# A hybrid decoder step: the input projection's matrix loaded once, six key/value buffers in place of eight, prompt work placed anew

## Chip, core and metric

The kernel runs on one core of a Trainium2 chip: TensorE (PE), VectorE (DVE), ScalarE (ACT), GpSimd (POOL) and SyncE (SP), each with an instruction stream of its own, and 16 DMA engines that move data between memory and the on-chip buffers. The metric is the device time of one run in microseconds (us); the value of a kernel is the median of its runs.

## What is computed

One layer of a decoder, for a prompt of 512 rows and for 8 sequences ("samples") of 8 new rows each with 4096 past rows, D = 1024, all in float32:

```
mod = silu(c) @ w_ada + b_ada                    # 6 x 1024 shifts, scales, gates per sequence
h   = rmsnorm(x) * (1 + sc1) + sh1
u, q, k, v = split(h @ w_in)                     # four parts of 512 columns
q, k = rmsnorm per head (8 heads x 64)
y_pool = (trailing mean of u over 2/4/8/16 rows - u) @ w_pool * pool_scale
y_attn = attention                               # prompt: causal; samples: the best 3 of 16
                                                 # blocks of 256 past rows, and the new rows
x += gt1 * (concat(y_pool, y_attn) @ w_out)
x += gt2 * moe(rmsnorm(x) ...)                   # 32 experts, two per row, 1024 -> 512 -> 1024
```

`w_in` is 1024 x 2048, four units of 2 MB: the pooling columns (unit 0), queries, keys, values. Every unit is needed for the prompt (512 rows) and for the samples (64 rows).

## The kernel before

The program has no scheduler. Each engine's stream is written out by hand, in a block of its own (`block.sync`, `block.scalar`, ...), and streams meet at semaphores. Large loads are issued by SyncE in the order of its stream and wait there for the buffer they go into.

**Start.** SyncE loads the prompt's rows xP into `wbuf` (2 MB), the first four units of `w_ada` into slots 0 to 3 of `ring` (six slots of 2 MB) and units 0 and 1 of `w_in` into slots 4 and 5; units 2 and 3 follow into slots 2 and 3 when the modulation's parts have read these (L284). TensorE makes the norm's sums, the four modulation parts (L1215), then the samples' projection with all four units (L1239), turns it over (L1245) and makes the head sums of the samples' query and key norms (L1261).

**Pairs.** The samples' attention goes over four pairs of sequences (`pair_loads`, `pe_pair`, `act_pair`, `dve_pair`). A pair has 32 blocks of 1 MB, numbered through from 0 to 127 (`x` in the code): 16 of keys and 16 of values, each 4 pages of 256 KB. Blocks go round through eight buffers in `ring`, slots 0 to 3 (`kslot`, `vslot`); block x is asked for when block x - 8 has been used (`kv_used`). TensorE scores key blocks (L1285) into two banks in turn; VectorE takes each block's maximum with its bias (L872) and ScalarE its sum (L610), which frees the bank. Then VectorE picks the three best blocks (L882 to L895), ScalarE takes exponentials (L628), TensorE turns the probabilities (L1315) and multiplies value blocks (L1292).

**Work beside the blocks.** After each block, every engine calls a function with the block's number and does what tables name there. In pairs 0 and 1 (`project`, `projected_out`, `beside`) this is the prompt's projection in 16 tiles (i, m), unit i and column group m, eight matmuls each (L1389, L1392), placed by `z_at`; the other eight parts of the modulation (`late_at`, L1215; their columns L1343), whose units SyncE loads into slots 4 and 5 ahead of the blocks in `late_load`; head sums, roots and norms of the prompt's queries and keys (`sum_at`, `root_at`, `norm_at`); pooling (`pool_at`) and its linear map (`ypool_at`). Unit 0 is read from slot 4, where it still lies; units 1, 2 and 3 are loaded a second time into `wbuf` (L324, L333), after blocks 3, 31 and 46. In pairs 2 and 3 it is the prompt's attention (scores L1439, softmax in VectorE L945 to L953 and ScalarE L734, turning L1407, values L1424) and the output projection, whose lower half (`lower_at`, L1449) uses the first half of `w_out` and whose upper half (`mix_at`, L1458) the second. Between pair 1 and pair 2 ScalarE issues seven transfers: `w_out`'s first half, xP again, xS, the router's weights and bias, and the stores of the prompt's keys and values (L695 to L701). It issues `w_out`'s second half when the last of the 16 attention parts is done (L727).

**Then** come the routing and the experts: for each of 32 experts three loads of 2 MB go into six slots of `ring` (L344), two experts deep, and TensorE multiplies (L1557, L1578). At the end the experts' rows are gathered and added.

## Time and profile before

| | us |
|---|---|
| median of 3 runs (lowest, highest) | 1083.69 (1081.87, 1084.32) |
| the profiled execution | 1081.94 |
| its span, first to last instruction | 1080.1 |
| granted TensorE clock, mean | 0.954 |
| moved by DMA | 412.89 MB |
| busy: PE / DVE / ACT / POOL | 873.1 / 251.6 / 252.2 / 118.0 |
| idle of PE at the first upper output tile (L1458) | 6.62 |

The profile is one execution. Busy time is summed over instructions; a stage's busy time must be set beside the stage's length. In an order of time, a row gives the start, the length, the engine, the line, the operation with what it writes and reads, a count, and in brackets the idle time of that engine before it and who ended it; rows next to each other can be merged. f32 matmuls count twice in such a count (two passes). PEclk is the granted TensorE clock as a share of the full one.

### The profile page before, as it was taken

What the parts mean: (1) busy time and instruction counts of PE and PEld (TensorE: products, weight loads), DVE (VectorE), ACT (ScalarE), POOL (GpSimd) and SP (SyncE); (2) the same over time, 40 slices, a digit from 0 to 9 for tenths busy, and PEclk for the clock granted to TensorE, in tenths of its full rate; (3) what the DMA queues carried; (4) which work ended last, traced back from release to release, by engine and by line L of the source; (5) the groups of instructions that cost most, each with busy time, mean ns of one, the idle gap of its engine ahead of it and who ended that gap; (6) DMA issues with size and microseconds to landing.
All of it is one profiled execution on the core that took longest, in us unless ns stands there. A gap on an engine that the chain in (4) does not pass through costs nothing.

```text
span 1080.1 us, 18695 instructions
## 1 busy us (share of the span) xinstructions
PE 873.1 (81%) x6996; PEld 447.7 (41%) x6996; DVE 251.6 (23%) x668; ACT 252.2 (23%) x669; POOL 118.0 (11%) x184
## 2 busy tenths in 40 slices
PE   4679998979978899789849997877777777777774
PEld 2223365324543355236444454433444443344443
DVE  0430201053345445132470000000000000000108
ACT  3201232225234454233122111011101101110111
POOL 0000022000000000000612121111111111111110
PEclk9889999998989899899968999999999999999997
DMA  9999999999799999899987999999999999999976
GB/s 370 418 404 394 340 401 401 394 399 385 256 372 396 386 320 312 311 383 348 394 315 287 425 426 427 428 423 429 427 425 428 427 425 425 427 429 426 425 298 188
DMA packets 110145, 412.89 MB, mean 382 GB/s; under 512 B 16540, under 2 KB 21277, under 8 KB 94851
## 3 DMA queue, kind: packets, MB, share of 16 engines
q1 hardware_dynamic: 101026, 391.01, 91.4%
q10 hardware_dynamic: 3712, 11.82, 2.8%
q0 software_dynamic: 5344, 9.26, 2.3%
q8 instruction: 36, 0.59, 0.2%
q14 instruction: 27, 0.21, 0.1%
HBM read 399.89 MB, written 20.20 MB: 389 GB/s over the span
## 4 chain that ended last, share of the span: by engine, by line
PE 43%; DMA 39%; DVE 9%; issue 3%; ACT 3%; SPq 1%; ACTq 1%; POOL 0%; POOLq 0%; DVEq 0%
DMA ring<-in_w_up 33%; PE bank L1557 9%; PE bank L1389 7%; PE bank L1292 4%; PE bank L1285 4%; PE bank L1392 3%; PE bank L1458 3%; DMA ring<-in_w_ada 2%; PE bank L1449 2%; PE bank L1578 2%; DMA ring<-in_w_in 2%; DMA ring<-in_kT 1%; DVE vP L841 1%; DVE ring L945 1%; PE bank L1439 1%
## 5 line engine op out<-in xcount | busy, mean ns | idle before, releaser
L1557 PE MATMUL bank<-ring,big 128*64 128x256 f32 x2048 | 237.7, 386 | 71.3 <-DMA ring<-in_w_up 42.2
L1557 PEld LDWEIGHTS bank<-ring,big 128*64 128x64 f32 x2048 | 149.6, 139 | 171.4 <-DMA ring<-in_w_up 54.1
L1578 PE MATMUL bank<-ring,big 128*64 128x512 f32 x512 | 116.9, 598 | 15.2 <-ACT big L790 15.2
L788 ACT ACTIVATE big<-bank 128x256 f32<-128x256 f32 x32 | 12.3, 384 | 387.7 <-PE bank L1557 387.7
L1137 DVE TENSOR_TENSOR big<-big,bank 128x256 f32<-128x256 f32 x32 | 13.5, 421 | 297.3 <-ACT big L788 297.3
L1285 PE MATMUL bank<-ring,part 128*32 128x512 f32 x512 | 69.7, 647 | 11.9 <-ACT big L610 8.8
L1292 PE MATMUL bank<-ring,big 128*32 128x128 f32 x2048 | 67.4, 278 | 0.0
L1578 PEld LDWEIGHTS bank<-ring,big 128*64 128x64 f32 x512 | 34.2, 136 | 77.3 <-issue 54.6
L452 POOL DMA_INDIRECT big<-h2d,topi x35 | 36.9, 1053 | 263.5 <-PE bank L1544 260.9
L1292 PEld LDWEIGHTS bank<-ring,big 128*32 128x32 f32 x2048 | 54.2, 111 | 14.5 <-issue 12.2
L1389 PE MATMUL bank<-hP,wbuf 128*128 128x512 f32 x128 | 56.8, 597 | 1.8 <-ACT vP L586 1.8
L1141 DVE COPY big<-bank 128x512 f32<-128x512 f32 x32 | 22.1, 691 | 150.9 <-PE bank L1578 150.9
L610 ACT ACTIVATE big<-bank 128x256 f32<-128x256 f32 x64 | 23.9, 378 | 126.2 <-DVE bmax L872 126.1
L488 POOL DMA_INDIRECT y<-big,topi x31 | 31.8, 1025 | 138.9 <-DVE big L1141 138.9
L872 DVE CUSTOM_DVE_ANT_0 big<-bank,cst 128x256 f32<-128x256 f32 x64 | 24.5, 420 | 92.9 <-PE bank L1285 92.8
L1389 PEld LDWEIGHTS bank<-hP,wbuf 128*128 128x128 f32 x128 | 23.8, 190 | 33.8 <-issue 31.1
L1458 PE MATMUL bank<-hP,ring 128*128 128x512 f32 x64 | 31.2, 633 | 6.6 <-issue 6.6
L438 POOL TENSOR_SCALAR hP<-hP,modT 128x512 f32<-128x512 f32 x8 | 12.4, 1562 | 209.0 <-DVE hP L988 209.0
L628 ACT ACTIVATE big<-big,ebias 128x256 f32<-128x256 f32 x64 | 31.7, 499 | 7.6 <-DVE ebias L895 7.6
L1285 PEld LDWEIGHTS bank<-ring,part 128*32 128x32 f32 x512 | 13.3, 113 | 48.4 <-issue 44.4
L621 ACT ACTIVATE big<-bank 128x512 f32<-128x512 f32 x32 | 18.9, 591 | 57.6 <-PE bank L1315 57.6
L1449 PE MATMUL bank<-hP,ring 128*128 128x512 f32 x64 | 29.4, 602 | 2.7 <-DVE ring L945 2.4
(307 smaller groups left out, 918.5 us busy)
## 6 DMA issues: line engine op xcount, KB each, us to landing
ring<-in_kT SPq DMA_DIRECT2D x256, 256.0 KB, 8.6
ring<-in_v SPq DMA_DIRECT2D x256, 256.0 KB, 7.8
ring<-in_w_gate SPq DMA_DIRECT2D x32, 2048.0 KB, 27.4
ring<-in_w_up SPq DMA_DIRECT2D x32, 2048.0 KB, 27.5
ring<-in_w_down SPq DMA_DIRECT2D x32, 2048.0 KB, 27.3
ring<-in_w_ada SPq DMA_DIRECT2D x12, 2048.0 KB, 14.0
ring<-in_w_in SPq DMA_DIRECT2D x4, 2048.0 KB, 25.2
wbuf<-in_w_in SPq DMA_DIRECT2D x3, 2048.0 KB, 14.0
```

Source lines behind the costliest of these rows:

```text
L452: pool.indirect_dma_start(Xg[p], None, h2d, bass.IndirectOffsetOnAxis(gix[p][:, :], 0), bounds_check=2 * NT - 1, oob_is_err=False).then_in ...
L488: pool.indirect_dma_start(y2, bass.IndirectOffsetOnAxis(six[p][:, :], 0), Yo[p], None, bounds_check=4 * NT - 1, oob_is_err=False)\
L628: act.activation(L[:, BLK * n:BLK * (n + 1)], L[:, BLK * n:BLK * (n + 1)], ACT.Exp, bias=ebias[:, n:n + 1], accum_out=esum[:, n:n + 1]).th ...
L872: ins = dve.tensor_tensor_reduce(L[:, CH * c + BLK * n:CH * c + BLK * (n + 1)], B[c % 2][:, BLK * n:BLK * (n + 1)], C["jbias"], 1.0, FLOOR ...
L1285: last = pe.matmul(B[c % 2][32 * j:32 * j + 32, :], qst[:, i, j, :], kslot[(2 * c + i) % 8][:, :, j, :], start=i == 0, stop=i == 1)
L1292: last = pe.matmul(B[4][32 * j:32 * j + 32, 128 * i:128 * i + 128], p[:, 32 * j:32 * j + 32], rhs[:, 128 * j:128 * j + 128], start=first, ...
L1389: last = pe.matmul(zbank[m][:, :], zw[:, k, 128 * m:128 * m + 128], hP[:, k, :], start=k == 0, stop=k == KT - 1)
L1392: last = pe.matmul(zbank[m][:, :], hP[:, k, 128 * m:128 * m + 128], w2[:, k, :], start=k == 0, stop=k == KT - 1)
L1449: last = pe.matmul(B[5][:, :], wo[0][:, k, 128 * m:128 * m + 128], mP[:, k, :], start=k == 0, stop=k == 3)
L1458: last = pe.matmul(B[5 + m % 2][:, :], wo[1][:, k, 128 * m:128 * m + 128], mP[:, 4 + k, :], start=k == 0, stop=k == 3)
L1557: last = pe.matmul(B[1 + w][64 * f:64 * f + 64, 0:256], xv[:, c, h, :], wv[:, k, 256 * f:256 * f + 256], start=k == 0, stop=k == KT - 1)
L1578: last = pe.matmul(B[4 + p][64 * h:64 * h + 64, :], av[:, c, f, :], wv[:, k, 512 * h:512 * h + 512], start=k == 0, stop=k == FF // 128 - 1)
```

## The change

- **One load of w_in.** The second loads of units 1, 2 and 3 go. All prompt tiles read the slots into which the units were first loaded (`win_slot`: 4, 5, 2, 3).
- **Six buffers.** Keys and values go round through six buffers (`KVS`): four in slots 0 and 1 of `ring`, two in `wbuf` (free once xP has been read). From block 64 on the last two lie in slot 2. Block x is asked for when block x - 6 has been used.
- **Two tiles ahead.** Tile (0,0) runs ahead of the samples' projection, tile (0,1) in three pieces between the turning and the samples' two head sums; the score of the new keys moves from ahead of pair 0's first block to ahead of its fifth, so that only the query norm stands ahead of the first block.
- **Tables.** `z_at`, the modulation's tables, `pool_at`, `lower_at`, `mix_at` and others have new numbers. Some: tiles (1,0) to (1,3) move from after blocks 12, 15, 19, 23 to after 7, 11, 15, 20; (2,0) from 32 to 27; (3,0) from 47 to 44; the first upper output tile from 104 to 101.
- **Large transfers by SyncE.** The seven transfers and `w_out`'s second half leave ScalarE's stream and stand in SyncE's behind blocks 66, 67, 69, 72, 75 and 80. `w_out`'s second half goes to slot 3. The experts' slots are permuted, and expert 1's first load stands ahead of expert 0's.

```diff
+KVS = 6
-        kv_full = [sem(f"kv_full{i}") for i in range(8)]
+        kv_full = [sem(f"kv_full{i}") for i in range(KVS)]
-        kslot = [ring[:, i * 2048:(i + 1) * 2048].rearrange("p (g j s) -> p g j s", g=PPC, j=4) for i in range(8)]
-        wo = [ring[:, (4 + i) * U:(5 + i) * U].rearrange("p (k n) -> p k n", k=4) for i in range(2)]
+        win_slot = (4, 5, 2, 3)
+        def kv_region(x):
+            r_ = x % KVS
+            if r_ < 4 or x >= 4 * NCH * 2:
+                return ring[:, r_ * 2048:(r_ + 1) * 2048]
+            return wbuf[:, (r_ - 4) * 2048:(r_ - 3) * 2048]
+        wo = [ring[:, i * U:(i + 1) * U].rearrange("p (k n) -> p k n", k=4) for i in (4, 3)]
+        eslot = [[ring[:, i * U:(i + 1) * U] for i in three] for three in ((1, 2, 0), (5, 3, 4))]
...
-        w_in_load = {31: 2, 46: 3}
-        late_load = (2, 12, 16, 22, 27, 33, 38, 50)
+        late_load = (10, 19, 26, 28, 35, 37, 44, 55)
-        late_at = {3: 0, 13: 1, 18: 2, 23: 3, 28: 4, 34: 5, 39: 6, 52: 7}
+        late_at = {13: 0, 22: 1, 29: 2, 31: 3, 38: 4, 40: 5, 49: 6, 57: 7}
...
@@ SyncE @@
+                if j in (0, 2):
+                    sp.wait_ge(s["zP"], 4 if j == 0 else 8)
                 else:
+                    sp.wait_ge(s["ada_part"], 4 + late_before[j])
...
                     if x == 4:
-                        sp.wait_ge(s["zS"], 2)
+                        sp.wait_ge(s["h_scaled"], 1 + KT)
+                    if x == 64:
+                        sp.wait_ge(s["zP"], 12)
                     sp.wait_ge(s["kv_used"], x + 1)
...
-                    if x == 3:
-                        sp.wait_ge(s["h_scaled"], 1 + KT)
-                        sp.dma_start(wbuf[:, :], w_in[1]).then_inc(s["w2_full"], 16)
-                    if x in w_in_load:
-                        i = w_in_load[x]
-                        sp.wait_ge(s["zP"], 4 * i)
-                        sp.dma_start(wbuf[:, :], w_in[i]).then_inc(s["w2_full"], 16)
+                    if x == 66:
+                        sp.wait_ge(s["normed"], 10)
+                        sp.dma_start(ring[:, 4 * U:5 * U], d["w_out"][0]).then_inc(s["wo_full0"], 16)
+                    if x == 67:
+                        sp.dma_start(wbuf[:, :], d["xP"]).then_inc(s["x_back"], 16)
+                    if x == 69:
+                        sp.wait_ge(s["ypool_out"], 4)
+                        sp.dma_start(uxr[:, NT:NT + KT * NS], d["xS"]).then_inc(s["x_back"], 16)
...
+                    if x == 80:
+                        sp.dma_start(ring[:, 3 * U:4 * U], d["w_out"][1]).then_inc(s["wo_full1"], 16)
...
+            sp.wait_ge(s["p_stored"], 16)
+            sp.dma_start(eslot[1][0], wg[1]).then_inc(e_full[1][0], 16)
             for i, w in enumerate((wg, wu, wd)):
-                sp.wait_ge(s["kv_used"], 8 + 2 * NCH * NB - NCH + 2 * i + 2)
+                sp.wait_ge(s["kv_used"], 2 * NCH * NB + 2 * i + 2)
                 sp.dma_start(eslot[0][i], w[0]).then_inc(e_full[0][i], 16)
@@ tables @@
-        z_at = {1: (0, 0), 3: (0, 1), 6: (0, 2), 8: (0, 3), 12: (1, 0), 15: (1, 1), 19: (1, 2), 23: (1, 3),
+        z_at = {1: (0, 2), 4: (0, 3), 7: (1, 0), 11: (1, 1), 15: (1, 2), 20: (1, 3), 27: (2, 0), 34: (2, 1),
...
@@ ScalarE, VectorE @@
+            act.wait_ge(s["zP"], 1)
+            act.activation(uX[:, 0, HIST:HIST + NP], B[7][:, :], ACT.Copy).then_inc(s["zP_out"], 1)
...
-            head_norm(0)
-            head_norm(1)
             then(dve.memset(qst, 0.0))
             then(dve.memset(L[:, PAST:PAST + 128], 0.0))
-            dve.wait_ge(s["normed"], 2)
+            head_norm(0)
+            dve.wait_ge(s["normed"], 1)
@@ TensorE @@
+            def pool_tile(m, bank, k):
+                return pe.matmul(bank[:, :], slot[4][:, k, 128 * m:128 * m + 128], hP[:, k, :], start=k == 0, stop=k == KT - 1)
+            for k in range(KT):
+                pe.wait_ge(s["h_ready"], k + 1)
+                last = pool_tile(0, B[7], k)
+            last.then_inc(s["zP"], 1)
...
+                    if j == 4:
+                        pe.wait_ge(s["hroot"], 6)
                     if j == 6:
-                        pe.wait_ge(s["hroot"], 6)
...
-                        pe.wait_ge(s["w2_full"], 16 * i)
                         pe.wait_ge(s["zP_out"], 4 * i)
-                    zw = w2 if i else slot[4]
+                    zw = slot[win_slot[i]]
```

Three places of the order, as the two programs give it. First TensorE's stream from the samples' projection to pair 0's first key blocks, before (the projection is L1239, the turning L1245, the head sums L1261, the new keys' scores L1276, key blocks L1285, a prompt tile L1389):

```order
L1239 MATMUL bank5<-ring,hS 64x512 x16
L1239 MATMUL bank6<-ring,hS 64x512 x16
L1245 MATMUL bank0<-cst,big 128x128 x4
L1245 MATMUL bank1<-cst,big 128x128 x4
L1261 MATMUL bank3<-vP,cst 128x256 x2
L1276 MATMUL bank3<-kS,part 32x64 x8
L1285 MATMUL bank0<-ring,part 32x512 x8
L1389 MATMUL bank6<-hP,ring 128x512 x8
```

and now (the tile ahead of the pairs is L1257, projection L1269, turning L1275, head sums L1290, key blocks L1326):

```order
L1257 MATMUL bank7<-hP,ring 128x512 x8
L1269 MATMUL bank5<-ring,hS 64x512 x16
L1269 MATMUL bank6<-ring,hS 64x512 x16
L1275 MATMUL bank0<-cst,big 128x128 x4
L1275 MATMUL bank1<-cst,big 128x128 x4
L1257 MATMUL bank4<-hP,ring 128x512 x2
L1290 MATMUL bank3<-vP,cst 128x256
L1257 MATMUL bank4<-hP,ring 128x512 x2
L1290 MATMUL bank2<-vP,cst 128x256
L1257 MATMUL bank4<-hP,ring 128x512 x4
L1326 MATMUL bank0<-ring,part 32x512 x8
```

Tile (0,0) stands ahead of the projection, tile (0,1) in pieces of 2, 2 and 4 matmuls around the head sums, and the new keys' scores no longer stand ahead of the first key block. Second, TensorE's stream at the end of pair 1's key blocks, before (tile (3,0) is L1392, the turning of probabilities L1315):

```order
L1285 MATMUL bank1<-ring,part 32x512 x8
L1285 MATMUL bank0<-ring,part 32x512 x8
L1285 MATMUL bank1<-ring,part 32x512 x4
L1261 MATMUL bank5<-ring,cst 128x512
L1261 MATMUL bank7<-ring,cst 128x512
L1285 MATMUL bank1<-ring,part 32x512 x4
L1392 MATMUL bank6<-wbuf,hP 128x512 x8
L1315 MATMUL bank0<-cst,big 128x128 x4
```

and now (tile (3,0) is L1436, the turning L1357):

```order
L1326 MATMUL bank1<-ring,part 32x512 x8
L1326 MATMUL bank0<-ring,part 32x512 x4
L1436 MATMUL bank6<-ring,hP 128x512 x8
L1326 MATMUL bank0<-ring,part 32x512 x4
L1326 MATMUL bank1<-wbuf,part 32x512 x4
L1290 MATMUL bank5<-ring,cst 128x512
L1290 MATMUL bank7<-ring,cst 128x512
L1326 MATMUL bank1<-wbuf,part 32x512 x4
L1357 MATMUL bank0<-cst,big 128x128 x4
```

The tile moved from behind the last key blocks, right ahead of the turning, to three blocks earlier; behind the last key block the turning now stands without a tile. Third, ScalarE's stream from the end of pair 1 into pair 2, before (the last copies of pair 1 are L642 and L648, the exponential of the prompt's attention L734):

```order
L642 ACTIVATE big<-bank4,st 128x256
L648 ACTIVATE hS<-bank2 64x4x16 x2
L695 DMA ring<-in_w_out 128x4096
L696 DMA wbuf<-in_xP 128x4096
L697 DMA uxr<-in_xS 128x512
L698 DMA uxr<-in_w_route 128x512
L699 DMA uxr<-in_b_route 128x36
L700 DMA out_kT<-kP 128x4x512
L701 DMA out_v<-vP 128x4x512
L734 ACTIVATE ring,uxr<-ring,uxr 128x128 x2
L610 ACTIVATE big,gsum<-bank0 128x256 x2
```

and now (the same instructions are L673, L679, L751 and L641):

```order
L673 ACTIVATE big<-bank4,st 128x256
L679 ACTIVATE hS<-bank2 64x4x16 x2
L751 ACTIVATE ring,uxr<-ring,uxr 128x128 x2
L641 ACTIVATE big,gsum<-bank0 128x256 x2
L730 ACTIVATE ring<-bank7 128x128
L751 ACTIVATE ring,uxr<-ring,uxr 128x256 x2
```

The seven transfers are gone from between the two pairs.

## Rows read from the trace of the kernel before

**Rows 1.** Busy times by stage: stretch, length, busy of each engine, PEclk, DMA share, GB/s.

```profile
71.20:179.50 108.30, 107.56 (x946) 52.59 (x939) 16.05 (x77) 30.10 (x97) 15.09 (x15) 0.98 1.01 382
179.50:311.20 131.70, 117.43 (x943) 55.48 (x942) 42.02 (x71) 43.10 (x118) 0.52 (x1) 0.96 0.97 359
311.20:432.00 120.80, 101.84 (x1034) 51.35 (x1033) 61.33 (x187) 55.25 (x186) 0.00 (x0) 0.94 0.99 360
432.00:525.00 93.00, 80.39 (x845) 41.19 (x843) 26.56 (x77) 28.48 (x94) 6.33 (x5) 0.94 0.97 354
...
568.20:1048.00 479.80, 382.70 (x2738) 202.60 (x2740) 35.49 (x64) 60.36 (x112) 79.46 (x131) 0.99 0.98 413
```

**Rows 2.** DMA issues of the whole run: count, KB each, median us to landing.

```profile
ring<-in_kT SPq DMA_DIRECT2D x256, 256.0 KB, 8.6
...
wbuf<-in_w_in SPq DMA_DIRECT2D x3, 2048.0 KB, 14.0
```

**Rows 3.** Order of time, program's head: start, us, engine, line, operation, [idle <-releaser].

```profile
39.78 5.36 ACT L516 ACTIVATE hP<-hP,modT 128x512 f32<-128x512 f32 x8 [4.59 <-DVE hP L540]
...
42.94 9.48 PE L1239 MATMUL bank<-ring,hS 128*64 128x512 f32 x32 [6.54 <-DMA ring<-in_w_in]
...
53.32 7.09 PE L1239 MATMUL bank<-ring,hS 128*64 128x512 f32 x32 [0.89 <-DMA ring<-in_w_in]
...
70.92 3.69 PE L1285 MATMUL bank<-ring,part 128*32 128x512 f32 x16
```

**Rows 4.** Order of time, TensorE in pairs 0 and 1.

```profile
83.61 1.90 PE L1215 MATMUL bank<-ring,tblS 128*32 128x512 f32 x16
...
176.10 1.96 PE L1292 MATMUL bank<-ring,big 128*32 128x128 f32 x64
...
182.51 1.07 PE L1285 MATMUL bank<-ring,part 128*32 128x512 f32 x8 [2.61 <-DMA ring<-in_kT]
...
236.12 3.30 PE L1285 MATMUL bank<-ring,part 128*32 128x512 f32 x16 [3.27 <-ACT big L610]
...
244.91 1.93 PE L1285 MATMUL bank<-ring,part 128*32 128x512 f32 x8 [5.48 <-ACT big L610]
...
250.87 7.13 PE L1392 MATMUL bank<-wbuf,hP 128*128 128x512 f32 x16
...
257.84 1.04 PE L1315 MATMUL bank<-cst,big 128*128 128x128 f32 x8
```

**Rows 5.** Busy times: projection's first half, norms, a stretch of blocks alone.

```profile
41.00:48.00 7.00, 5.06 (x14) 1.68 (x16) 3.38 (x6) 4.14 (x7) 1.12 (x5) 0.51 1.03 432
60.00:71.00 11.00, 3.78 (x34) 1.94 (x36) 7.86 (x16) 1.67 (x4) 0.00 (x0) 0.72 1.03 406
470.00:480.00 10.00, 6.70 (x33) 2.12 (x32) 6.34 (x24) 3.16 (x13) 0.00 (x0) 1.00 1.05 387
```

**Rows 6.** Order of time, ScalarE's roots in pair 1.

```profile
219.26 1.27 ACT L586 ACTIVATE vP<-bank,cst 128x512 f32<-128x512 f32 x2
```

**Rows 7.** Order of time, start of pair 2: ScalarE's last bulk transfer, TensorE's wait.

```profile
314.32 5.07 ACTq L701 DMA_DIRECT2D out_v<-vP  x1
...
320.57 0.47 PE L1407 MATMUL bank<-cst,ring 128*128 128x128 f32 x1 [5.79 <-DVE ring L953]
```

**Rows 8.** DMA queues from 311 to 340 us (q10 ScalarE's, q1 SyncE's), and landing.

```profile
q10 hardware_dynamic: 1762, 6.81, 58.2%
q1 hardware_dynamic: 2708, 4.93, 45.3%
...
ring<-in_kT SPq DMA_DIRECT2D x24, 256.0 KB, 13.5
```

**Rows 9.** Order of time, pair 3: w_out's second half asked for, and its first uses.

```profile
441.84 0.36 ACTq L727 DMA_DIRECT2D ring<-in_w_out  x1
...
454.05 5.34 PE L1458 MATMUL bank<-hP,ring 128*128 128x512 f32 x8 [6.62 <-issue]
...
461.17 3.70 PE L1458 MATMUL bank<-hP,ring 128*128 128x512 f32 x8
```

More of the change, by code:

```diff
@@ L172, in build_kernel @@
         pst = uxr[:, 2800:2812]
-        w2 = wbuf[:, :].rearrange("p (k n) -> p k n", k=KT)
         h2tok = big[:, 0:TT * D].rearrange("p (t n) -> p t n", t=TT)
@@ L1246, in _ @@
                 last.then_inc(s["zS_turned"], 1)
+            for k in range(2):
+                pool_tile(1, B[4], k)
             pe.wait_ge(s["zS_out"], 4)
@@ L1258, in head_sum @@
                 if i in (4, 7):
-                    pe.wait_ge(s["ada_done"], 2 + 4 + (6 if i == 4 else 7))
+                    pe.wait_ge(s["ada_done"], 2 + 4 + (4 if i == 4 else 6))
                 pe.matmul(hbank[i][:, 0:w], C["heads"], hsq[i][:, 0:w], start=True, stop=True).then_inc(s["hsum"], 1)
             head_sum(0)
+            for k in range(2, 4):
+                pool_tile(1, B[4], k)
             head_sum(1)
+            for k in range(4, KT):
+                last = pool_tile(1, B[4], k)
+            last.then_inc(s["zP"], 1)
             def pe_pair(pr, point):
@@ L1273, in pe_pair, with new_scores @@
                     pe.wait_ge(s["p_stored"], 14)
-                for j in range(4):
-                    for i in range(2):
-                        last = pe.matmul(B[3][32 * j:32 * j + 32, 0:NS], qst[:, i, j, :], kS[:, j, :], start=i == 0, stop=i == 1)
-                last.then_inc(s["new_scored"], 1)
-                for c in range(NCH):
-                    for i in range(2):
-                        pe.wait_ge(kv_full[(2 * c + i) % 8], 16 * PPC * (4 * pr + c // 4 + 1))
+                def new_scores():
+                    for j in range(4):
+                        for i in range(2):
+                            last = pe.matmul(B[3][32 * j:32 * j + 32, 0:NS], qst[:, i, j, :], kS[:, j, :], start=i == 0, stop=i == 1)
+                    last.then_inc(s["new_scored"], 1)
+                if pr:
+                    new_scores()
+                for c in range(NCH):
+                    if c == 2 and pr == 0:
+                        pe.wait_ge(s["normed"], 2)
+                        new_scores()
+                    for i in range(2):
+                        x = 32 * pr + 2 * c + i
+                        pe.wait_ge(kv_full[x % KVS], 16 * PPC * (x // KVS + 1))
                         if i == 0:
@@ L1284, in pe_pair @@
                         for j in range(4):
-                            last = pe.matmul(B[c % 2][32 * j:32 * j + 32, :], qst[:, i, j, :], kslot[(2 * c + i) % 8][:, :, j, :],
+                            last = pe.matmul(B[c % 2][32 * j:32 * j + 32, :], qst[:, i, j, :], k_at(x)[:, :, j, :],
                                              start=i == 0, stop=i == 1)
@@ L1303, in chunk_values @@
                     for i in range(2):
-                        pe.wait_ge(kv_full[(2 * g + i) % 8], 16 * PPC * (4 * pr + 2 + g // 4 + 1))
+                        x = 32 * pr + 16 + 2 * g + i
+                        pe.wait_ge(kv_full[x % KVS], 16 * PPC * (x // KVS + 1))
                         for t in range(4):
-                            last = values(PT[g % 3][:, 128 * t:128 * t + 128], i, vslot[(2 * g + i) % 8][:, t, :], False, False)
+                            last = values(PT[g % 3][:, 128 * t:128 * t + 128], i, v_at(x)[:, t, :], False, False)
                         last.then_inc(s["kv_used"], 1)
@@ L1391, in project @@
                         else:
-                            last = pe.matmul(zbank[m][:, :], hP[:, k, 128 * m:128 * m + 128], w2[:, k, :],
+                            last = pe.matmul(zbank[m][:, :], hP[:, k, 128 * m:128 * m + 128], zw[:, k, :],
                                              start=k == 0, stop=k == KT - 1)
```

105 lines of the change are left out of this document (53 added, 52 removed).

## Prediction

> **What bounds the kernel now.** I read a table of busy times by stage first, then the order of time of TensorE and of the engines that it waits for. The reader is to see three regimes. From 568.2 to 1048.0 us, the experts, the transfers set the pace: TensorE is busy 382.7 of 479.8 us, and 413 GB/s move, the most of any stage [rows 1]. No line of this stage changes in what it does, so it keeps its length and moves as a block. The four pairs of sequences, 71.2 to about 525, are another matter. In pair 0 TensorE is busy 107.56 of 108.3 us while the transfers run at 382 GB/s: both are at their limits. In pair 1 it is 117.43 of 131.7, in pair 2 101.84 of 120.8, in pair 3 80.39 of 93 [rows 1]. The first thing to ask is therefore not what the saved bytes are worth, but what TensorE waits for in these stages.
>
> I make the sum against the profiled execution's 1081.94 us: a span of 1080.1 and 1.84 around it. The median of the runs, 1083.69, lies 1.75 above it. About 0.2% (2.2 us) is what a measurement of this kernel can tell from no change.
>
> **Bytes.** Three loads of 2048 KB into wbuf go [rows 2]: 6.29 MB, at pair 0's 382 GB/s 16.5 us of transfer time. TensorE does every multiplication that it did. The bytes pay only where a transfer is what it waits for, so they enter through the terms below and are not added.
>
> **Head of the program.** Prompt tile (0,0) now stands ahead of the samples' projection. Its operand is complete when ScalarE ends at 39.78 + 5.36 = 45.1 [rows 3]; a tile is 7.13 us [rows 4]. The projection's first half took 9.48 us against 7.09 for the second: TensorE had waited 6.54 us, and from 41 to 48 its granted clock was 0.51, the lower of its two levels [rows 3, 5]. The tile may run in that cold stretch and end between 46 (paced by ScalarE) and 49.7, and two halves of 7.1 put the projection's end at 60.4 to 63.9, where it was 60.4; I take 63. Tile (0,1) goes into the norms, where TensorE worked 3.78 of 11 us at a granted clock of 0.72 [rows 5]. The first key block no longer waits for the keys' norm. I set the first score at 72, where it was 70.9 (bounds 70 to 73): +1.1. It then finds a warm engine: the first two blocks took 3.69 against 1.07 for one later [rows 3, 4], 1.6 us back.
>
> **Pair 0.** By TensorE's work alone its last value block, which ended at 176.10 + 1.96 = 178.1 [rows 4], would end near 168.6: +1.1 start, -1.6 clock, -7.1 for one tile fewer (eight stood there, seven do now: two went ahead, one of pair 1 comes in), -1.9 for one part of the modulation fewer [rows 4]. The transfers do not allow that. A block is 1.05 MB, 2.71 us at the 387 GB/s of a stretch with blocks alone [rows 5]; a modulation load is 2.10 MB, 5.1 us at the 413 of the experts [rows 1]. With six buffers, the load that is issued ahead of block 10 waits until tile (0,3) has freed its slot: 72 + five blocks + two tiles = 91.6. From there to block 31 the queue carries 22 blocks (59.6 us) and four modulation loads (20.4): 171.6. With the landing, the block's own use and the modulation part behind it, some 4 us by estimate, pair 0 ends near 175.5. So TensorE, freed of two tiles, starves for some 7 us and the gain is 2.5. Bounds: 0 to 9.
>
> **Pair 1.** Its TensorE work falls by a tile (-7.1) and grows by a modulation part (+1.9). Its first key block waited 2.61 us, behind a reload of the matrix that is gone: -2.6 [rows 4]. Waits of 3.27 and 5.48 us stood where ScalarE released a bank late, because VectorE worked through four norms between two blocks' scores [rows 4]; tile (3,0) now stands among those blocks and fills them: -8.7. But that tile used to stand at the end of the key blocks, where it covered the choice of blocks and the first exponentials (250.87 to 257.84); nothing is left there: +6.9. The modulation part at block 38 waits for roots that a tile used to hide: VectorE and ScalarE need about 3 us after block 37, roots of 1.27 us the last of it [rows 6], and one block hides 1 of them: +2. Sum -7.6: -8. The queue needs 32 blocks and four loads, 107 us of about 123, so it does not decide here. Bounds -13 to -3.
>
> **Pair 2.** ScalarE issued seven bulk transfers ahead of its first exponential; the last of them held it 5.07 us, and TensorE stood 5.79 us at 320.57 [rows 7]. SyncE issues them now. That would be -5. But they now stand in one queue with the key blocks: 2.1 + 2.1 MB behind blocks 66 and 67, 0.5 behind 69, then two stores of 1.05. Counting on from the last values of pair 1, with each block asking for the release of the sixth before it, block 68 lands some 13 us into the pair and block 70 at 20. At the pair's mean of a block every 3.8 us (120.8 over 32, [rows 1]) they were due at 15 and 23, and its key blocks, without the pause ahead of the value blocks, run somewhat ahead of the mean. I take +2 (bounds -5 to +10).
>
> What the trace shows of two queues is that while ScalarE's moved, it took 58.2% of the engines' time and SyncE's 45.3%, and key pieces needed 13.5 us to land instead of 8.6 [rows 2, 8]. The Trainium skill, DMA: Bandwidth & Descriptors, section "Queues, rings and completion order", says that an engine serves the queues with work in turn, packet by packet, and one queue in its order; the trace agrees with the first half. By the second half a key block behind a bulk load can't pass it, which speaks against this part of the change; it is the rival below that ends at 1077.
>
> **Pair 3.** TensorE waited 6.62 us ahead of the first upper output tile, which began 12.2 us after ScalarE had asked for w_out's second half at 441.84, and then ran 5.34 against 3.70 for the next [rows 9]: it had cooled. The load now follows block 80 into a slot that is free long before: -8 (bounds -9 to -3, since six buffers may take some back). The queue needs 26 blocks, 70 us, for a pair of 85. The experts' first load is issued earlier, but what opens that stage is the routing chain behind pair 3, and the loads are there before it: 0.
>
> **Sum.** +1.1 and -1.6 are in pair 0's figure. -2.5 - 8 + 2 - 8 = -16.5. 1081.94 - 16.5 = 1065.4; I forecast 1065.
>
> **The rivals.**
> *Six buffers starve TensorE (slower).* A buffer's turn is landing (8.6 us, [rows 2]), a modulation load in front (5.1), and the tile and block that hold it (7.13 + 1.07): 21.9 us, over six buffers 3.65 per block. If every block of pairs 0 and 1 took that turn, 64 would need 234 us; with 17 for two choices and pair ends, pair 2 would start at 323 instead of 311.2: +11, and with +2 and -8 the run is 1087. It decides from a mean turn of about 21.6 us; eight buffers have room up to 29. Against it: most blocks meet neither a load nor a tile, and landing is 8.6 only when the queue is full. 7%.
> *The bulk loads hold up pair 2.* All of +10 there, and half of pair 3's 8 given back to late blocks: -10.5 + 10 - 4 = -4.5, 1077. For it: 6.8 MB (17.6 us) enter the queue with six blocks of reserve where there were eight. Against it: pair 2 uses a block every 3.8 us (120.8 over 32) and needs 2.71. 18%.
> *No starvation.* Pair 0 gains 9, pair 2 its 5, pair 1 and 3 as above: -30, 1052. For it: the landing is short when the queue is not full. 13%.
> *Nothing.* The tiles moved ahead come back as waits for blocks, everywhere: pairs 0 to 2 at -11 + 11, pair 3 given back: 1082. 3%.
>
> **How the numbers follow.** Forecast 59% (1058 to 1071 on its own), the others 7, 18, 13 and 3%. The range reaches from 1052, the case without starvation, to 1077, the bulk case; beyond lie some 15 to 20%. Faster by over 0.2%: 59 + 18 + 13 less a rest of 1, 0.89; within it 0.04; slower 0.07.
>
> **What would show it.** After the change: no load of the matrix into wbuf; TensorE busy through the norms; the first score near 72; waits for key and value blocks between blocks 20 and 31; pair 1's norm waits gone and a wait of about 7 us ahead of its first transposes; pair 2 starting near 300; no 5.8 us wait of TensorE at its start but waits for blocks 68 to 71; no wait at the first upper output tile; the experts 16 us earlier and as long. It is wrong if waits for blocks add up to more than 25 us in pairs 0 to 2, or if pair 2 begins before 294.

## The result, and the profile after

| | before | after |
|---|---|---|
| median of 6 runs each (lowest, highest), us | 1082.78 (1079.88, 1084.32) | 1073.28 (1071.21, 1076.53) |
| ratio of after to before, 95% interval | | 0.9921 [0.9901, 0.9941] |
| the profiled execution (its span), us | 1081.94 (1080.1) | 1076.53 (1074.7) |

The change makes the kernel 0.8% faster, 8 to 10 us. The forecast was 1065. The profiled execution of after is the longest of its six, so profile against profile shows 5.4 us of the gain.

Where the time went, by the starts of the stages (the first key block; the score of the new keys in pairs 1, 2 and 3; the first product behind pair 3; the first expert):

| us | pair 0 starts | pair 0 | pair 1 | pair 2 | pair 3 | routing | experts and end |
|---|---|---|---|---|---|---|---|
| before | 70.9 | 108.5 | 131.7 | 120.9 | 93.0 | 43.2 | 511.8 |
| after | 73.0 | 108.0 | 126.1 | 128.0 | 84.0 | 44.1 | 511.4 |
| difference | +2.1 | -0.5 | -5.6 | +7.1 | -9.0 | +0.9 | -0.4 |
| forecast | (+1.1) | -2.5 with the start | -8 | +2 | -8 | 0 | 0 |

Busy times by stage after the change, beside [rows 1]; columns: stretch, length, busy of PE, PEld, DVE, ACT, POOL with counts, PEclk, DMA share, GB/s:

```profile
72.97:181.01 108.04, 98.62 (x911) 48.44 (x910) 16.31 (x76) 29.44 (x95) 15.09 (x15) 0.97 0.98 361
181.01:307.14 126.13, 113.83 (x958) 55.84 (x957) 42.50 (x73) 43.29 (x119) 0.52 (x1) 0.96 0.94 341
307.14:435.13 127.99, 104.67 (x1035) 52.67 (x1034) 61.28 (x187) 55.51 (x186) 0.00 (x0) 0.91 0.98 357
435.13:519.17 84.04, 77.43 (x844) 39.28 (x843) 26.72 (x77) 28.73 (x95) 6.38 (x5) 1.00 1.00 363
563.30:1042.60 479.30, 380.79 (x2738) 202.33 (x2740) 35.50 (x64) 60.30 (x112) 79.47 (x131) 1.00 0.98 413
```

Pair 0, where TensorE was busy 107.56 of 108.3, now has 9.4 us of idle time in almost the same length. Pair 2 is the stage that became longer, and its mean granted clock fell from 0.94 to 0.91. The experts didn't change.

TensorE's own waits after the change, in order of time (start, us, engine, line, operation, idle time before it and who ended it):

```profile
157.41 1.37 PE L1333 MATMUL bank<-ring,big 128*32 128x128 f32 x32 [4.37 <-DMA ring<-in_v]
159.99 1.93 PE L1333 MATMUL bank<-ring,big 128*32 128x128 f32 x32 [1.21 <-DMA ring<-in_v]
161.85 8.62 PE L1433 MATMUL bank<-hP,ring 128*128 128x512 f32 x16
...
190.53 7.13 PE L1433 MATMUL bank<-hP,ring 128*128 128x512 f32 x16 [3.55 <-ACT vP L615]
...
249.65 2.10 PE L1357 MATMUL bank<-cst,big 128*128 128x128 f32 x8 [5.80 <-ACT big L659]
...
307.39 1.06 PE L1326 MATMUL bank<-ring,part 128*32 128x512 f32 x8
...
308.80 1.92 PE L1326 MATMUL bank<-ring,part 128*32 128x512 f32 x16
...
317.01 1.93 PE L1326 MATMUL bank<-ring,part 128*32 128x512 f32 x8 [4.70 <-DMA ring<-in_kT]
...
324.77 1.94 PE L1326 MATMUL bank<-ring,part 128*32 128x512 f32 x8 [5.42 <-DMA ring<-in_kT]
...
331.66 1.07 PE L1326 MATMUL bank<-ring,part 128*32 128x512 f32 x8 [1.10 <-DMA ring<-in_kT]
...
448.70 3.70 PE L1502 MATMUL bank<-hP,ring 128*128 128x512 f32 x8
```

The first two rows are starvation in pair 0, waits for a block that has not landed (8.17 us over four waits). The tile behind them took 8.62 us instead of 7.13: it began cold, that is at the lower clock level (the granted clock from 160 to 170 us was 0.76). The 190.53 row, a wait for the square roots of the prompt's norms ahead of tile (2,1), stands in no step of the forecast. Before the change the same tile waited 1.83 us for the same roots:

```profile
197.77 7.13 PE L1389 MATMUL bank<-hP,wbuf 128*128 128x512 f32 x16 [1.83 <-ACT vP L586]
```

The 249.65 row is the uncovered choice of blocks. The five rows from 307.39 are key blocks of pair 2: eight matmuls are one block, so they are block 64, blocks 65 and 66, and then 67, 68 and 70, which TensorE waited for (block 69, without a wait, is left out). The waits stand where before ScalarE's issuing held TensorE 5.79 us [rows 7]. The last row answers to [rows 9]: the first upper output tile neither waits nor runs cold.

The transfers show what the waits don't. Busy times in four slices from 60 to 100 us, before the change and then after it (last column GB/s):

```profile
60.00:70.00 10.00, 3.30 (x14) 1.43 (x12) 7.51 (x14) 1.67 (x4) 0.00 (x0) 0.74 1.02 402
70.00:80.00 10.00, 9.48 (x44) 3.78 (x45) 1.36 (x8) 0.84 (x4) 0.00 (x0) 0.74 1.03 392
80.00:90.00 10.00, 10.00 (x48) 3.67 (x47) 0.78 (x4) 2.09 (x7) 0.00 (x0) 1.00 1.06 389
90.00:100.00 10.00, 10.00 (x48) 4.07 (x47) 0.97 (x5) 1.44 (x5) 0.00 (x0) 1.00 1.03 406
```

```profile
60.00:70.00 10.00, 9.79 (x40) 4.46 (x37) 4.67 (x10) 1.55 (x4) 0.00 (x0) 1.00 0.82 303
70.00:80.00 10.00, 10.00 (x36) 3.81 (x35) 4.06 (x11) 1.55 (x6) 0.00 (x0) 1.00 0.56 166
80.00:90.00 10.00, 10.00 (x57) 3.88 (x56) 0.92 (x6) 1.44 (x5) 0.00 (x0) 1.00 0.78 265
90.00:100.00 10.00, 9.46 (x40) 3.44 (x39) 1.56 (x8) 2.16 (x9) 2.51 (x6) 1.00 0.74 272
```

TensorE is busier after the change, but the four rates add up to 583 GB/s less; over slices of 10 us that is 5.8 MB. Leaving out the reloads saved 6.3 MB in the whole run. The kept matrix holds four slots. The last of the six buffers is asked for by 60.0 us, from 68 to 74 us the transfers stand almost still, and then a buffer comes free only as TensorE scores a block, with tiles between the blocks. Slot 4 is free behind tile (0,3): SyncE asks for the first late modulation load at 92.02. From 100 to 210 us the transfers run at 387 to 408 GB/s.

### The profile page after: what moved, and what is told of

The parts are those of the page before. It is cut to its first block and busy times, and to the rows that moved or that the text cites. A ratio compares the mean times of both kernels' runs of the same rounds, so it can differ in the third digit from the quotient of the medians.

```text
span 1074.7 us, 18692 instructions
## 1 busy us (share of the span) xinstructions
PE 872.6 (81%) x6996; PEld 449.8 (42%) x6996; DVE 251.9 (23%) x668; ACT 252.9 (24%) x669; POOL 118.0 (11%) x184
## 5 line engine op out<-in xcount | busy, mean ns | idle before, releaser
L1160 DVE TENSOR_TENSOR big<-big,bank 128x256 f32<-128x256 f32 x32 | 13.5, 421 | 298.0 <-ACT big L805 298.0
L1433 PE MATMUL bank<-hP,ring 128*128 128x512 f32 x160 | 72.7, 608 | 4.1 <-ACT vP L615 3.5
L1326 PE MATMUL bank<-ring,part 128*32 128x512 f32 x432 | 56.9, 626 | 12.5 <-DMA ring<-in_kT 12.5
L1333 PE MATMUL bank<-ring,big 128*32 128x128 f32 x1728 | 58.6, 283 | 8.2 <-DMA ring<-in_v 8.2
L1164 DVE COPY big<-bank 128x512 f32<-128x512 f32 x32 | 22.1, 692 | 150.9 <-PE bank L1622 150.9
L1333 PEld LDWEIGHTS bank<-ring,big 128*32 128x32 f32 x1728 | 46.3, 113 | 20.7 <-issue 14.9
L1433 PEld LDWEIGHTS bank<-hP,ring 128*128 128x128 f32 x160 | 30.3, 194 | 44.6 <-issue 38.7
L641 ACT ACTIVATE big<-bank 128x256 f32<-128x256 f32 x64 | 23.9, 378 | 79.3 <-DVE bmax L895 79.2
L1493 PE MATMUL bank<-hP,ring 128*128 128x512 f32 x64 | 29.6, 605 | 2.8 <-DVE ring L968 2.4
L1357 PE MATMUL bank<-cst,big 128*128 128x128 f32 x128 | 21.4, 297 | 11.1 <-ACT big L659 11.1
L1502 PE MATMUL bank<-hP,ring 128*128 128x512 f32 x64 | 29.6, 605 | 0.0
```

Source lines behind the costliest of these rows:

```text
L641: ins = act.activation(unused[2 * (c % 4) + n], B[c % 2][:, BLK * n:BLK * (n + 1)], ACT.Copy, accum_out=gsum[:, 2 * c + n:2 * c + n + 1])
L1326: last = pe.matmul(B[c % 2][32 * j:32 * j + 32, :], qst[:, i, j, :], k_at(x)[:, :, j, :], start=i == 0, stop=i == 1)
L1333: last = pe.matmul(B[4][32 * j:32 * j + 32, 128 * i:128 * i + 128], p[:, 32 * j:32 * j + 32], rhs[:, 128 * j:128 * j + 128], start=first, ...
L1433: last = pe.matmul(zbank[m][:, :], zw[:, k, 128 * m:128 * m + 128], hP[:, k, :], start=k == 0, stop=k == KT - 1)
L1493: last = pe.matmul(B[5][:, :], wo[0][:, k, 128 * m:128 * m + 128], mP[:, k, :], start=k == 0, stop=k == 3)
L1502: last = pe.matmul(B[5 + m % 2][:, :], wo[1][:, k, 128 * m:128 * m + 128], mP[:, 4 + k, :], start=k == 0, stop=k == 3)
```

## The experiments

Twelve kernels ran, each against the kernel before on the same chip. Ratios are to before, with 95% intervals; the changed kernel itself stands at 0.9921. Lengths of pairs and waits are read from one profiled execution of each. The edits are given in short, and `...` marks what is left out.

**1. Is it the one queue that makes pair 2's blocks late?**

```
- SyncE, behind blocks 66 to 75: w_out[0], xP, xS, w_route, b_route, out_kT, out_v
+ ScalarE, behind act_pair(1): the same seven, in the order of before
```

> The changed kernel, with w_out's first half, the prompt's and samples' x, the routing weights and the two stores issued by ScalarE behind pair 1 again, as before; all else as changed. After the change pair 2 took 127.7 us (307.4 to 435.1), where it took 120.8 before, with waits of 4.70 and 5.42 us for key blocks in its first 20 us. Theory A, one queue: these waits stand behind 2.1 + 2.1 MB in SyncE's queue. Off it, they shrink to under 3 us together, ScalarE's issuing costs TensorE its 5 to 6 us again, and pair 2 takes about 121 to 123: the run is 4 to 6 us faster than the changed kernel (1067 to 1069). Theory B, six buffers: the key blocks were late because only six can be under way, whichever queue the bulk is in; then waits of about 10 us stay, the 5.8 us come on top, and the run is 4 to 6 us slower than the changed kernel (1077 to 1080).

1082.21 us, 0.9975 [0.9961, 0.9989]. Theory B, even a little worse than it said. TensorE at the start of pair 2, with the bulk on its own queue:

```profile
315.84 0.47 PE L1442 MATMUL bank<-cst,ring 128*128 128x128 f32 x1 [5.50 <-DVE ring L967]
...
325.72 1.93 PE L1317 MATMUL bank<-ring,part 128*32 128x512 f32 x8 [5.99 <-DMA ring<-in_kT]
330.85 1.94 PE L1317 MATMUL bank<-ring,part 128*32 128x512 f32 x8 [0.37 <-DMA ring<-in_kT]
335.95 1.94 PE L1317 MATMUL bank<-ring,part 128*32 128x512 f32 x8 [2.54 <-DMA ring<-in_kT]
```

The block waits are 8.9 us instead of 11.2, and the 5.5 us of issuing are back; pair 2 took 132.9 us, 4.9 more than after the change. So a queue of its own gives the key blocks 2.3 us at most (the stop of 5.5 us ahead of them also gave them time to land); the bytes are in their way in either queue. Moving the issue to SyncE was worth some 6 us (0.9975 against 0.9921).

**2. The same question from the other side: fewer bytes in front.**

```
- if x == 66:  wait normed 10; load w_out[0]
+ if x == 58:  wait normed 10; load w_out[0]
- norm_at = {..., 56: 6, 57: 7, 58: 8, 59: 9}
+ norm_at = {..., 51: 6, 52: 7, 53: 8, 54: 9}
```

> The changed kernel with w_out's first half asked for ahead of block 59 instead of 67, in the 250 to 300 us where the transfers ran at 144 to 367 GB/s, and for that the keys' four norms moved from VectorE's points 56 to 59 to 51 to 54. Theory A, one queue: one of two 2.1 MB loads is no longer in front of pair 2's key blocks: the two waits (4.70 + 5.42) fall to about 5 together, pair 2 takes 5 us less (about 122.5), the run is about 5 us faster than the changed kernel (1068). Theory B, six buffers: pair 2 keeps its 127.7 within 1.5 us and the run its 1073.

1069.12 us, 0.9864 [0.9846, 0.9882]. The block waits of pair 2 are 5.3 us, as theory A said, and the pair takes 118.8 instead of 128.0: 9.2 us for 5.9 us of waits. The same instructions were also busy for less time, 100.2 us instead of 104.7. That is the clock, in the pair's first 30 us, of after and then of this run (PEclk is the third column from the end):

```profile
307.00:337.00 30.00, 17.37 (x122) 5.24 (x120) 11.32 (x40) 8.62 (x33) 0.00 (x0) 0.77 1.03 398
```

```profile
308.00:338.00 30.00, 22.14 (x140) 7.04 (x139) 15.28 (x51) 11.35 (x42) 0.00 (x0) 0.89 1.05 395
```

The two levels are 0.5 and 1.0, so at 0.77 near half of the stretch is at the lower one, and TensorE is busy 17.4 us where it is busy 22.1 here. Both runs move some 397 GB/s, and what differs is whether 2.1 MB of that could have gone earlier. The four norms moved with the load; what they alone do was not tried. Together with the first run, pair 2's loss is bulk bytes (the large transfers) ahead of six buffers, not the order in a queue.

**3. Pair 0: are the early idle transfers paid back later?**

```
- z_at = {1: (0, 2), 4: (0, 3), 7: (1, 0), 11: (1, 1), ...}; late_load = (10, ...)
+ z_at = {5: (0, 2), 6: (0, 3), 9: (1, 0), 12: (1, 1), ...}; late_load = (13, ...)
```

> The changed kernel with prompt tiles (0,2) and (0,3) behind blocks 5 and 6 instead of 1 and 4 (the next two tiles behind 9 and 12 instead of 7 and 11), and the first modulation load asked for ahead of block 13 instead of 10. Theory A, early idle transfers: after the change the transfers fell to 166, 265 and 272 GB/s in the ten-microsecond slices from 70 to 100 us, some 12 us of transfer time lost, because six full buffers were emptied at the pace of the two tiles between them; pair 0's end (181.0) is set by the queue from there on. With six blocks scored first, these slices are above 370, the waits for value blocks at 130 to 160 us (8.2) fall to under 2, and pair 1 begins at 173 to 176: the run is 5 to 8 us faster than the changed kernel, 1065 to 1068. Theory B, six buffers' turn: the waits depend on the turn of each buffer in the second half of the pair, not on what was lost earlier: they stay above 6 us and the run within 2 us of 1073.

1070.45 us, 0.9863 [0.9843, 0.9883]. Between the two theories. With six blocks scored in one go, their buffers are asked for again at once:

```profile
70.00:80.00 10.00, 9.93 (x74) 3.45 (x73) 5.65 (x21) 2.67 (x13) 0.00 (x0) 1.00 0.55 169
80.00:90.00 10.00, 10.00 (x30) 4.02 (x29) 0.00 (x0) 1.06 (x5) 0.00 (x0) 1.00 1.04 384
90.00:100.00 10.00, 9.46 (x41) 3.48 (x40) 1.56 (x8) 2.17 (x9) 2.51 (x6) 1.00 1.05 401
```

The slices from 80 on are full; the one from 70 is not, since TensorE starts at 73. The block waits fell from 8.17 to 4.94 us, and pair 0 from 108.0 to 104.5. TensorE did the same work in another order.

**4. Six buffers alone, on the kernel before.**

```
- kslot, vslot: 8 regions of ring, y % 8
+ KVS = 6: 6 regions, x % 6 (experts' first loads in the order 1, 2, 0)
```

> The kernel before with one part of the change alone: six key and value buffers instead of eight; the matrix is still loaded again, the bulk transfers and the tiles stand where they were. Theory A: eight buffers were only used where the queue carried a load ahead of the blocks; six cost pairs 0 to 3 together 2 to 5 us, most of it in pair 0, which had no slack: 1085 to 1088. Theory B, six buffers as such starve TensorE: each of pairs 0 to 2 loses 5 us or more: 1097 or more.

1101.06 us, 1.0149 [1.0131, 1.0166]: 16 us slower. Theory B in the sum, but not evenly: pairs 0 to 3 took 113.0, 135.0, 131.5 and 93.1 us, so +4.5, +3.3, +10.6 and +0.1. Pair 2 of this kernel:

```profile
327.86 0.47 PE L1407 MATMUL bank<-cst,ring 128*128 128x128 f32 x1 [5.32 <-DVE ring L953]
...
336.54 1.94 PE L1285 MATMUL bank<-ring,part 128*32 128x512 f32 x8 [4.78 <-DMA ring<-in_kT]
...
346.76 1.94 PE L1285 MATMUL bank<-ring,part 128*32 128x512 f32 x8 [3.25 <-DMA ring<-in_kT]
```

Two block waits, 8.0 us together, that eight buffers did not have (0.26 us there). Two of eight buffers cost most where bulk loads come in. In pair 3 a block wait of 5.54 us took the place of the wait at the first upper output tile. By the two ratios, the rest of the change is worth 1.0149 - 0.9921, some 25 us, if the two parts add up.

**5. The saved bytes alone, on the kernel before.**

```
- loads of w_in[1..3] into wbuf behind blocks 3, 31, 46, and the waits for them
```

> The kernel before with the three 2.1 MB reloads of the input matrix left out (the prompt's later tiles multiply by what stands in the buffer, so values differ, and the routing behind them may too); eight buffers, and everything else where it was. Theory A, bytes pay only where TensorE waits for one: pair 1's wait of 2.61 us for its first key block goes, pair 0, with TensorE busy 107.56 of 108.3, keeps its length, and the experts start 2 to 4 us earlier than 568.3. Theory B, the transfers set the pace of pairs 0 and 1: 6.3 MB at some 390 GB/s are 16 us, and the experts start 10 to 16 us earlier.

1077.24 us, 0.9946 [0.9930, 0.9962]. Pair 0 took 108.3, pair 1 128.9, pair 2 120.1: theory A up to there (pair 2 began 3.3 us earlier). The experts started 7.3 earlier, more than it said, because pair 3 came out 3.4 shorter: TensorE's wait for w_out's second half, which this run does not touch, was 3.58 us in this execution and not 6.62. That wait varies, and the forecast took it from one execution. So the saved bytes alone are worth 5.8 us by the ratio, with eight buffers.

**6. Undoing the early load of w_out's second half.**

```
- SyncE, behind block 80: load w_out[1]
+ ScalarE, behind the prompt's last attention tile: load w_out[1]
```

> The changed kernel with w_out's second half asked for by ScalarE behind the prompt's last attention tile again, as before. Theory A: the wait of 6.6 us ahead of the first upper output tile and the cold tile behind it come back: pair 3 takes 92 to 93.5 us instead of 84.0, the run 1081 to 1083. Theory B, pair 3 became shorter for another reason (the upper tiles were moved from block 104 to 101, the load is hidden anyway): less than 3 us come back.

1079.93 us, 0.9974 [0.9957, 0.9992]. The wait and the cold tile came back:

```profile
451.62 5.37 PE L1502 MATMUL bank<-hP,ring 128*128 128x512 f32 x8 [4.56 <-issue]
459.63 3.70 PE L1502 MATMUL bank<-hP,ring 128*128 128x512 f32 x8
```

Pair 3 took 89.3 us and the run is 1 us short of theory A's range: the cause is A's, the size smaller. 5.3 of the 9.0 hang on this load. 2.1 of the rest are the difference between the waits of before and of this run (6.62 and 4.56; whether it comes from the execution or from the tile's new place is open), 1.3 a shorter wait for the exponentials in pair 3 (3.82 before, 2.50 in both others).

**7. Are the root waits of pair 1 TensorE's own?**

```
- 34: (2, 1), 36: (2, 2)
+ 36: (2, 1), 37: (2, 2)
```

> The changed kernel with prompt tile (2,1) behind block 36 instead of 34 and (2,2) behind 37 instead of 36, so that the roots that TensorE waited for at 190.5 us (3.55, ahead of tile (2,1)) and at 212.3 (2.16, ahead of a modulation part) have a block or a tile beside them. Theory A, TensorE's own path sets pair 1: both waits fall under 1 us together, pair 1 takes 120 to 122 us instead of 126.1, the run 1067 to 1069. Theory B, pair 1 is held by the blocks' transfers: the waits come back in front of key or value blocks and pair 1 stays above 125.

1076.06 us, 0.9932 [0.9908, 0.9955]: no gain, theory B. The root waits (5.71) are gone, and in their place stand block waits:

```profile
191.31 1.40 PE L1326 MATMUL bank<-wbuf,part 128*32 128x512 f32 x8 [4.64 <-DMA wbuf<-in_kT]
194.01 1.94 PE L1326 MATMUL bank<-ring,part 128*32 128x512 f32 x8 [1.30 <-DMA ring<-in_kT]
```

Here the transfers hold TensorE as much as the roots did; taking the nearer wait away showed the other.

**8. All of it together.** The edits of runs 2, 3 and 7, and tile (2,0) behind block 24 instead of 27.

> The changed kernel with the edits of three other runs together (tiles (0,2) and (0,3) behind blocks 5 and 6, the first modulation load ahead of block 13; w_out's first half ahead of block 59 with the norms at 51 to 54; tiles (2,1) and (2,2) behind 36 and 37), and tile (2,0) behind block 24 instead of 27, ahead of the blocks that were waited for. If the losses in pairs 0, 1 and 2 are separate (theory A), the lengths are about 101, 121, 119 and 83 us, the experts start near 543 and the run is 1052 to 1057. If a stage that ends earlier finds its blocks late (theory B, the transfers then set all of pairs 0 and 1), pairs 0 and 1 together stay above 228 and the run above 1060.

1067.79 us, 0.9852 [0.9825, 0.9878]. Theory B: pairs 0 and 1 took 104.0 and 128.3, 232.3 together. Pair 0's wait only moved behind the tile (4.74 us in all), pair 1 kept 5.37 us of block waits.

**9. Fewer bytes in pairs 0 and 1, with no instruction of TensorE moved.**

```
- ring[:, i*U:(i+1)*U] <- w_ada[4 + j]
+ ring[:, i*U:i*U + U/2] <- w_ada[4 + j][:, 0:U/2]
```

> The changed kernel with only the first half of each of the eight late modulation loads moved (1.05 MB instead of 2.10; the other half of each part multiplies by what stands in the buffer, so values differ, and the routing behind them may too). 8.4 MB less, some 21 us of transfers at 390 GB/s, all of it ahead of 260 us; no instruction of TensorE changes. Theory A, from 100 us on the queue sets pair 0's pace: the waits for blocks (8.2) and the cold tile behind them go, pair 0 takes 97 to 99 us instead of 108.0, pair 1 keeps its 126 because TensorE waits for roots and for the choice there, and pair 2 begins at 296 to 299. Theory B, six buffers' turn alone delays the blocks: half of the waits or more stay, and pair 0 takes over 103 us.

1065.74 us, 0.9823 [0.9791, 0.9855]. Theory A: 1.44 us of block waits stay in pair 0, and pair 2 began at 299.2, just past its range. Pair 0 and pair 1, and then the waits of pair 1:

```profile
72.41:171.37 98.96, 95.51 (x910) 47.26 (x909) 16.32 (x76) 29.45 (x95) 15.10 (x15) 1.00 0.97 354
171.37:299.24 127.87, 115.57 (x958) 56.50 (x957) 42.49 (x73) 43.28 (x119) 0.52 (x1) 0.95 0.85 302
```

```profile
180.89 8.83 PE L1433 MATMUL bank<-hP,ring 128*128 128x512 f32 x16 [3.55 <-ACT vP L615]
204.37 3.25 PE L1238 MATMUL bank<-ring,tblS 128*32 128x512 f32 x16 [2.16 <-ACT vP L615]
241.71 2.10 PE L1357 MATMUL bank<-cst,big 128*128 128x128 f32 x8 [5.80 <-ACT big L659]
```

Pair 0 gave 9.1 us, nearly all that its waits and its cold tile had cost. Pair 1 gave nothing at 302 GB/s: there TensorE's chain of roots and choice is the bound, with the transfers close behind (run 7).

**10. Runs 2 and 3 together**, the tiles of pair 1 as in the change.

> The changed kernel with two of the edits tried alone: tiles (0,2) and (0,3) behind blocks 5 and 6 (with the first modulation load ahead of block 13), and w_out's first half ahead of block 59 with the norms at 51 to 54. The tiles (2,0) to (2,2) stand as in the changed kernel. If the two gains are separate (theory A), pairs 0 to 3 take 104.5, 126 to 128, 119 and 83 us: the run is 1062 to 1066. If the earlier pair ends only meet later blocks (theory B, as when the tiles at the roots were moved as well: 1067.8), it stays at 1067 or above.

1064.85 us, 0.9818 [0.9790, 0.9846]. Theory A: 104.0, 126.5, 120.7 and 84.2 us.

**11. The other bulk loads later too**, on top of run 10.

```
- xP behind 67, xS and routing behind 69, stores behind 72 and 75, w_out[1] behind 80
+ xP behind 71, xS and routing behind 73, stores behind 84 and 90, w_out[1] behind 87
- lower_at = {71: 0, 75: 1, ..., 95: 6, 99: 7}
+ lower_at = {75: 0, 79: 1, ..., 95: 5, 97: 6, 99: 7}
```

> The kernel of the run with two edits (tiles behind blocks 5 and 6, w_out's first half early), and the prompt's x asked for behind block 71 instead of 67, the samples' x and the routing weights behind 73 instead of 69, the two stores behind 84 and 90 instead of 72 and 75, w_out's second half behind 87 instead of 80, and the eight lower output tiles from block 75 on instead of 71. Theory A, the wait of some 5 us in pair 2's first key blocks is the prompt's x in front of them: it falls under 1.5, pair 2 takes 112 to 115 us instead of 119, the run is 3 to 6 us faster than the one with two edits. Theory B, the blocks are late there because pair 2 begins with too few of them loaded, whatever else is in the queue: the wait stays above 3 us and the run within 2 us.

1062.93 us, 0.9800 [0.9776, 0.9825]; its interval covers run 10's ratio, so no gain is shown. Mixed: pair 2 took 114.8 us, as theory A said, but a block wait of 3.91 stayed, as theory B said, and pair 3 took 86.8, 2.6 more.

**12. The uncovered choice of blocks in pair 1**, on top of run 11.

```
- 44: (3, 0);  norm_at = {40: 2, 41: 3, 42: 4, 43: 5, ...}
+ 47: (3, 0);  norm_at = {35: 2, 36: 3, 39: 4, 40: 5, ...}
```

> The kernel of the run with the later bulk loads (1062.9 us), with prompt tile (3,0) behind block 47 instead of 44, and the norms of pieces 2 to 5 at VectorE's points 35, 36, 39 and 40 instead of 40 to 43, beside the tiles behind 34, 36 and 39. Theory A, TensorE's own path sets the second half of pair 1: the tile covers the choice of blocks and the first exponentials, the wait of 5.80 us ahead of pair 1's transposes goes, the norms beside tiles hold up no scores, and pair 1 takes 121 to 123 us instead of 127.4, the run 1056 to 1059. Theory B, the norms hold up scores again (3.3 and 5.5 us stood there before the change), or the blocks come late: pair 1 takes 126 us or more and the run is within 2 us of 1063.

1055.83 us, 0.9745 [0.9723, 0.9767]. Theory A, and more: pair 1 took 119.0 us instead of 127.4.

```profile
176.76:295.79 119.03, 111.79 (x958) 54.65 (x957) 42.67 (x73) 43.22 (x119) 0.52 (x1) 0.99 1.02 377
```

```profile
231.72 1.07 PE L1326 MATMUL bank<-wbuf,part 128*32 128x512 f32 x8
232.71 7.13 PE L1436 MATMUL bank<-ring,hP 128*128 128x512 f32 x16
239.69 1.04 PE L1357 MATMUL bank<-cst,big 128*128 128x128 f32 x8
```

The tile runs while VectorE chooses, and the transposes behind it don't wait. The norms hold up no scores at their new points; what moving them gave by itself wasn't tried. Of the 8.4 us, 5.8 are that wait; in this execution the tile at pair 1's roots also ran warm (7.13 against 9.81, 2.7 us). This version beats the kernel before by 2.6% and the change by 1.8 (0.9745 against 0.9921).

## Why the prediction was wrong

The direction was right and the changed kernel lies in the range, but the size was nearly twice what came: -16.5 by its sum, -8.6 by the ratio of the medians (-5.4 between the two profiled executions). The steps that failed are pairs 0, 1 and 2: pairs 0 and 2 in what six buffers and the transfers cost, pair 1 in a wait and some work of TensorE that the sum left out. Pair 3 held.

- **Head.** Forecast: first score at 72, projection's end at 63. It was 72.97 and 63.8. Tile (0,0) took 9.62 us from 40.35 and ended at 50.0, just past the late bound of 49.7.
- **Pair 0: forecast -2.5, came +1.6** (its start's +2.1 with it). The mechanism was right: the load at 91.6 came at 92.02, the queue set the pace, and run 9 shows that its bytes are the cause. The size was off: the forecast gave 7 us of starvation; 8.17 of waits, 1.5 of a cold tile and 1 of a later start came. And the forecast let the pair end 4 us behind its last block's turn in the queue. But the last waits stood at blocks 26 and 27: behind them TensorE had 21 us of work of its own (160.0 to 181.0), with a tile and two parts of the modulation in it, and this work set the end. Run 3 shows what the forecast did not look at: where the tiles stand among the first blocks decides how much the queue carries before 100 us.
- **Pair 1: forecast -8, came -5.6.** The norm stalls and the key wait went, the uncovered choice cost 5.80 (forecast 6.9), the roots at block 38 2.16 (forecast 2). Two steps were missed. One is tile (2,1): with the tile behind block 32 gone to pair 0, nothing hides the first roots, and TensorE waits 3.55 us where it waited 1.83. Run 7 shows that this wait was not to be had for free. The other is work: it fell by 3.6 us (117.43 to 113.83) and not by 5.2. The sum has the part of the modulation that comes in but not the columns made behind each part (L1385), of which pair 1 has two sets more than before: 5.30 us instead of 3.18. And two of the waits are followed by slow work, a part at 3.34 us instead of 1.90 and the transposes at 2.10 instead of 1.04.
- **Pair 2: forecast +2, came +7.1.** This is the largest miss. The working put the loss of one queue and six buffers at 7 against 5 gained. The waits were 11.2, and the clock fell with them. Both sides of its comparison were off. Block 68 was to land 13 us into the pair and be due at 15, by the pair's mean of 3.8 us a block. It came 17.6 us into the pair (324.77), and TensorE stood ready for it at 12.2; it was ready for block 67 after 5.2 us, since the first key blocks go much faster than the mean. The rival named for this case (+10) was nearer. Of its two reasons, one queue in which a block can't pass is not what runs 1 and 4 show: with the bulk on ScalarE's queue 8.9 us of the waits stay, and six buffers alone bring 8.0 us of them into the kernel before. The other, bulk bytes ahead of a reserve of six blocks, is what runs 1, 2 and 4 show. At the 398 GB/s of the pair's first 30 us, 2.1 MB take 5.3 us, about the length of each of the two waits (4.70 and 5.42); with eight blocks of reserve the kernel before waited 0.26. The trace of before gave the sign of it: key pieces landed in 13.5 us instead of 8.6 [rows 2, 8].

The Trainium skill, DMA: Bandwidth & Descriptors, section "Issuing engines are not separate DMA queues", says that transfers started by different engines share the same 16 DMA engines and interleave, and that more issuing engines only save the time to issue, usually small. Run 1 agrees with the first half (8.9 us of waits against 11.2). On the second the measurement decides: the time to issue was not small here, ScalarE spent 7.6 us on the seven transfers (307.1 to 314.7), and TensorE stood 5.50 us for it.

- **Pair 3: forecast -8, came -9.0.** Right, and run 6 shows the cause for 5.3 of it. The size rests partly on one execution's wait.
- **Routing and experts: forecast 0, came +0.5.** Right; the gather's wait was 2.15 instead of 1.04.
- **The rivals.** Six buffers starving TensorE was given 7%, on the ground that most blocks meet neither a load nor a tile. Run 4 shows six buffers at +16 on the kernel before, 7.7 us of it in pairs 0 and 1, which that rival meant (it put +11), and more in pair 2; it did not decide here because the other edits gave some 25 back. The turn of 21.6 us from which it was to decide comes out nearly, at 21.4, only without the 17 us for choices and pair ends that the same sum adds: with them, a pair 2 that starts at 300.7 gives (300.7 - 72 - 17) / 64 x 6 = 19.8. "No starvation" is refuted by pairs 0 and 2.
- **What was to show it.** The waits for blocks in pairs 0 to 2 add to 19.4 us, under the 25 set as the limit; pair 2 began at 307, not near 300; the experts came 5 us earlier, not 16.

What stays open: how the 2.7 us between runs 11 and 12 at the tile behind pair 1's first roots divide between chance and order (below), and whether run 11 gains anything over run 10.

## What to carry to other kernels

When a kept operand is paid for with buffers, price the transfers that can't start: here the transfers moved over a third less from 60 to 100 us, 5.8 MB where the kept matrix saved 6.3 in all, and two buffers alone were worth 16 us on the kernel before. Compare a block's landing with when the engine wants it at the pace of those very blocks, not at the mean of the stage. A wait removed in a stage where the transfers are close behind can come back as a wait for them (run 7); halve a load to see which of the two bounds the stage. Bulk bytes in front of a reserve of buffers cost most of their time here in whichever queue they stood, so move them to where the transfers idle, and put a tile where TensorE would otherwise wait for a choice.
